# The second layer's first modulation and norm, and the final norm, made inside the stages before them

### What does this kernel compute?

```python
def trunk_layer(x, cvec, ...):
    sh1, sc1, gt1, sh2, sc2, gt2 = modulation(cvec, w_mod, b_mod)   # silu(cvec) @ w_mod + b_mod
    h = rmsnorm(x, g_norm1) * (1 + sc1) + sh1
    zin = h @ w_in
    # attention, bidirectional state space scan (SSD), convolution branch, each projected
    x = x + gt1 * ((g_a * o_attn + g_s * o_ssd + g_c * o_conv) @ w_out)
    h2 = rmsnorm(x, g_norm2) * (1 + sc2) + sh2
    return x + gt2 * peer(h2)        # 128 gathered expert rows (u and v) a token

for l in range(2):
    x = trunk_layer(x, ...)
y = rmsnorm(x, g_final)
```

### What was edited?

In the first layer the SSD stage makes four more modulations, of the second layer's chunks 0 to 3 (numbered 12 to 15), after units 7 to 10; gate 3 of the first branch is made with gate 2 before unit 4's product. The second layer no longer has its first stage. In the last tile's expert loop the norm of tiles 0 and 1 is made at batch 2, the modulation columns at batch 4, their transposes at batches 5 and 6; tile 2 follows after the last batch. In the second layer the same place makes the final norm and the stores. The chunks loaded ahead are three, of the input projection, each as soon as its ring buffer has been read for the last time; the order of row buffers in the last 50 gathers is changed for that.

```diff
-LATE_ATTENTION, LATE_SSD, LATE_BRANCHES = [4, 5], [6, 7, 8, 9, 10], [11]
-LATE_UNITS = [0, 3, 6, 11]
-GATES_BEFORE = {0: (0, 1), 4: (2,), 7: (3,)}
+LATE_ATTENTION, LATE_BRANCHES = [4, 5], [11]
+NEXT = [12, 13, 14, 15]
+def late_ssd(l):
+    return [6, 7, 8, 9] + (NEXT if l + 1 < DEPTH else []) + [10]
+def late_units(l):
+    return [0, 3, 6, 7, 8, 9, 10, 11] if l + 1 < DEPTH else [0, 3, 6, 11]
+def gates_before(l):
+    return {0: (0, 1), 4: (2, 3)} if l + 1 < DEPTH else {0: (0, 1), 4: (2,), 7: (3,)}
...
-while len(ROW_OF) < T * SLOTS:
+while len(ROW_OF) < T * SLOTS - 50:
     ROW_OF += [0, 1, 6, 7, 2, 3, 8, 9, 4, 5, ROW_C]
-ROW_OF = ROW_OF[:T * SLOTS - 10] + [9, ROW_C, 4, 5, 6, 7, 0, 1, ROW_E, ROW_C]
+ROW_OF = ROW_OF[:T * SLOTS - 50]
+ROW_OF += ([0, 1, 6, 7, 2, 3, 8, 9, 4, 5, ROW_C, ROW_E] * 5)[:50]
+NORM_AT, NMODT_AT, NN1_AT = 2, 4, (5, 6)
...
-def expert_order():
+def next_order(l, b):
+    if b == NORM_AT:
+        yield "NORM", None, (0, 1)
+    if l + 1 < DEPTH:
+        if b == NMODT_AT:
+            yield "NMODT", None, None
+        if b in NN1_AT:
+            yield "NN1", NN1_AT.index(b), None
+def expert_order(l):
...
+            if t == T - 1:
+                yield from next_order(l, b)
         yield "OUT", t, None
+    yield "NORM", None, (T - 1,)
+    if l + 1 < DEPTH:
+        yield "NN1", T - 1, None
...
-AHEAD = RING + 1
+AHEAD = RING
+AHEAD_CHUNKS = [W_GLU, W_GLU + 1, W_GLU + 2]
...
     def load_ahead(self, sp, l):
+        places = [self.place(("big", W_PQ + k // 2 - 1)) // CHUNK if 2 <= k < 10 else None for k in range(ROWS)]
         for n in range(AHEAD):
-            assert self.chunks[n] == ("big", W_MOD + n)
-            src = self.io["w_big"][bass.ds(l, 1), W_MOD + n].rearrange("a p n -> p (a n)")
+            done = max(i for i in range(T * SLOTS) if places[ROW_OF[i]] == n)
+            sp.wait_ge(self.S["v_done"], done // BATCH + 1)
+            src = self.io["w_big"][bass.ds(l, 1), AHEAD_CHUNKS[n]].rearrange("a p n -> p (a n)")
...
+            def next_norm(tiles):          # ScalarE
+                if tiles[0] == T - 1:
+                    nc.scalar.activation(st[:, 62:63], K.eps, ACT.Sqrt)
+                for t in tiles:
+                    act.wait_ge(S["x_out"], t + 1)
+                    nc.scalar.activation(K.hn[:, t, :], K.x[:, t, :], ACT.Square, accum_out=st[:, 56 + t:57 + t]).then_inc(S["next_sq"], 1)
...
             if l + 1 < DEPTH:
-                sp.wait_ge(S["v_done"], T * NB - 1)
+                sp.dma_start(nmods[0:2, :], io["mod_scratch"][:, 0:FIRST * 512]).then_inc(S["next_rows"], 16)
                 K.load_ahead(sp, l + 1)
+            else:
+                sp.dma_start(gf, io["g_final"].to_broadcast([P, D])).then_inc(S["next_rows"], 16)
+                for t in range(T):
+                    sp.wait_ge(S["next_h"], t + 1)
+                    sp.dma_start(io["y"][t * P:(t + 1) * P, :], yf[t]).then_inc(S["stores"], 16)
...
     for l in range(DEPTH):
-        modulate_and_norm(K, l)
+        K.begin(l)
+        if l == 0:
+            modulate_and_norm(K, l)
...
-    final_norm(K)
```

More of the change, by code:

```diff
@@ L155, in ssd_order @@
             yield "AB1", units[i]
-        if i in LATE_UNITS:
-            yield "MOD", LATE_SSD[1 + LATE_UNITS.index(i)]
+        if i in late_units(l):
+            yield "MOD", late_ssd(l)[1 + late_units(l).index(i)]
         if i >= 1:
             u = units[i - 1]
-            for m in GATES_BEFORE.get(i - 1, ()):
+            for m in gates_before(l).get(i - 1, ()):
                 yield "GATE", m
@@ L196, in modulation @@
         G.add(("mod", n), by)
-        use(("big", W_MOD + n), ("mod", n))
-    for what, i in first_norm_order():
+        use(mod_chunk(n), ("mod", n))
+    for what, i in first_norm_order() if l == 0 else ():
         if what == "mod":
@@ L245, in plan @@
             use(("ukv", 0), (step, h))
-    for n in LATE_SSD[:1]:
+    for n in late_ssd(l)[:1]:
         modulation(n, "act")
@@ L256, in plan @@
     G.add(("cb", 1), "dve")
-    for step, u in ssd_order():
+    for step, u in ssd_order(l):
         if step == "MOD":
@@ L297, in plan @@
     G.rotate(range(6))
-    for step, t, i in expert_order():
+    for step, t, i in expert_order(l):
+        if step == "NMODT":
+            G.add(("nmodT", 0), "dve")
+        if step == "NN1":
+            G.add(("nn1", t, 0), "act")
+            G.add(("nn1", t, 1), "dve")
         if step == "PQ":
@@ L501, in __init__ @@
         self.nc, self.io = nc, io
-        self.G, self.chunks, self.last, self.acc_before = plan()
-        self.extra = self.chunks.index(("big", W_PQ + 1))
+        self.begin(0)
         self.C = nc.alloc_sbuf_tensor("consts", [P, N_CONST], F32)
@@ L527, in __init__, with begin @@
         self.sums = nc.dram_tensor("sums_scratch", (2, 96, P), F32, kind="Internal").ap()
+    def begin(self, l):
+        self.layer, self.loaded, self.pe_at, self.takes = l, 0, 0, {"act": 0, "dve": 0, "norm": 0}
+        self.G, self.chunks, self.last, self.acc_before = plan(l)
+        self.extra = self.chunks.index(("big", W_PQ + 1))
     def at(self, off, *shape):
@@ L552, in place @@
         n = self.chunks.index(chunk)
-        beside = n == self.extra or (self.layer and n == RING)
-        return (RING if beside else self.turn(n) % RING) * CHUNK
+        return (RING if n == self.extra else self.turn(n) % RING) * CHUNK
     def turn(self, n):
@@ L775, in scales, with turn, until @@
     def scales(n):
-        return n in (8, 9)
+        return n in (8, 9, 14, 15)
+    def turn(self, n):
+        return late_all(self.K.layer).index(n)
+    def until(self, n):
+        return late_all(self.K.layer)[:self.turn(n) + 1]
     def load_bias(self, sp, l, n):
         K = self.K
-        if n > FIRST:
-            sp.wait_ge(K.S["mod_done"], n - FIRST)
+        if self.turn(n):
+            sp.wait_ge(K.S["mod_done"], self.turn(n))
         rows = K.io["mod_rows"]
-        sp.dma_start(self.bias, rows[bass.ds(l, 1), n * 512:(n + 1) * 512].to_broadcast([2, 512])).then_inc(K.S["bias_landed"], 16)
+        own, m = l + n // 12, n % 12
+        sp.dma_start(self.bias, rows[bass.ds(own, 1), m * 512:(m + 1) * 512].to_broadcast([2, 512])).then_inc(K.S["bias_landed"], 16)
         if self.scales(n):
-            g = 7 * D + (n - 8) * 512
-            sp.dma_start(self.gain, rows[bass.ds(l, 1), g:g + 512].to_broadcast([2, 512])).then_inc(K.S["bias_landed"], 16)
+            g = 7 * D + (n - 8) * 512 if n < 12 else 6 * D + (n - 14) * 512
+            sp.dma_start(self.gain, rows[bass.ds(own, 1), g:g + 512].to_broadcast([2, 512])).then_inc(K.S["bias_landed"], 16)
     def store(self, sp, n):
         K = self.K
-        sp.wait_ge(K.S["mod_done"], n - FIRST + 1)
-        sp.dma_start(K.io["mod_scratch"][:, n * 512:(n + 1) * 512], self.r).then_inc(K.S["mod_stored"], 16)
+        m = n % 12
+        sp.wait_ge(K.S["mod_done"], self.turn(n) + 1)
+        sp.dma_start(K.io["mod_scratch"][:, m * 512:(m + 1) * 512], self.r).then_inc(K.S["mod_stored"], 16)
     def take(self, act, n):
@@ L806, in finish @@
         K.wait_taken(pool, ("mod", n))
-        pool.wait_ge(K.S["bias_landed"], 16 * sum(1 + self.scales(i) for i in range(FIRST, n + 1)))
+        pool.wait_ge(K.S["bias_landed"], 16 * sum(1 + self.scales(i) for i in self.until(n)))
         ins = K.nc.gpsimd.tensor_tensor(self.r, self.r, self.bias, ALU.add)
@@ L810, in finish @@
             ins.then_inc(K.S["mod_biased"], 1)
-            pool.wait_ge(K.S["mod_biased"], n - 7)
+            pool.wait_ge(K.S["mod_biased"], sum(self.scales(i) for i in self.until(n)))
             ins = K.nc.gpsimd.tensor_tensor(self.r, self.r, self.gain, ALU.mult)
@@ L819, in spread, with norm_act_stats @@
     return bass.AP(tensor=t.tensor, offset=v * D, ap=[[0, P], [6 * D, 2], [1, D]])
-def norm_act_stats(K, act, sq, which, before=0):
+def norm_act_stats(K, act, sq):
     nc, S = K.nc, K.S
@@ L826, in norm_act_stats, with norm_stats_dve @@
         if t:
[L827 to L835, removed]
-    nc, S = K.nc, K.S
[L838 to L842, removed]
+            act.wait_ge(S["first_sq"], t)
+        nc.scalar.activation(sq, K.x[:, t, :], ACT.Square, accum_out=K.st[:, t:t + 1]).then_inc(S["first_sq"], 1)
+    act.wait_ge(S["first_var"], 1)
+    nc.scalar.activation(K.st[:, 3:6], K.st[:, 0:3], ACT.Sqrt).then_inc(S["first_sqrt"], 1)
+def norm_stats_dve(K, dve):
+    nc, S = K.nc, K.S
+    s = K.st[:, 0:3]
+    dve.wait_ge(S["first_sq"], 3)
+    nc.vector.tensor_scalar(s, s, 1.0 / D, EPS, ALU.mult, ALU.add).then_inc(S["first_var"], 1)
+    dve.wait_ge(S["first_sqrt"], 1)
+    r = K.st[:, 3:6]
     dve.wait_ge(S["dve_step"], K.dve_steps(nc.vector.reciprocal(r, r)))
@@ L976, in _ @@
         def _(sp):
+            if l:
+                K.loaded = AHEAD
+                sp.dma_start(K.vec[:, :], io["vecs"][bass.ds(l, 1)].rearrange("a p n -> p (a n)")).then_inc(S["loads2"], 16)
```

(100 more changed lines are left out.)

92 lines of the change are left out of this document (41 added, 51 removed).

### What does the profiler show before the change?

One profiled execution on the slowest core, in us unless ns is written; L12 is line 12 of the kernel. 1 busy time (PEld: TensorE's weight loads), 2 busy tenths in 40 slices (PEclk: granted clock), 3 DMA queues, 4 the chain that ended last, 5 costly groups with the idle time before them and its releaser, 6 DMA issues. The chain is left out here.

```text
span 3522.7 us, 41764 instructions
## 1 busy us (share of the span) xinstructions
PE 2721.0 (77%) x15518; PEld 1227.8 (35%) x15518; DVE 2085.1 (59%) x4857; ACT 829.0 (24%) x1940; POOL 978.9 (28%) x868
## 2 busy tenths in 40 slices
PE   7999899998656556656589999999986565566654
PEld 4555655565211101111055556555642111011110
DVE  4975641167696776555469566311766957765554
ACT  1126740032222111111111266300322221111111
POOL 0000410013445444444200004000244454444442
PEclk8999999998766665565699999999986676666656
DMA  5231542349999999999942315323599999999997
GB/s 221 101 112 67 200 166 110 138 160 414 420 417 420 421 417 416 418 421 421 399 164 99 113 72 217 143 96 133 227 420 420 411 420 421 416 417 416 421 421 301
DMA packets 135067, 1022.30 MB, mean 290 GB/s; under 512 B 15296, under 2 KB 17024, under 8 KB 25292
## 3 DMA queue, kind: packets, MB, share of 16 engines
q0 software_dynamic: 110592, 805.36, 55.3%
q1 hardware_dynamic: 20400, 201.50, 14.9%
q10 hardware_dynamic: 3872, 12.78, 1.0%
HBM read 1015.48 MB, written 4.10 MB: 289 GB/s over the span
## 5 line engine op out<-in xcount | busy, mean ns | idle before, releaser
L2420 DVE CUSTOM_DVE_ANT_0 arena<-arena 128x1024 f32<-128x1024 f32 x768 | 927.7, 1224 | 568.0 <-DMA arena<-in_experts_dram,arena 564.6
L2007 POOL DMA_INDIRECT arena<-in_experts_dram,arena x768 | 871.0, 1134 | 1216.3 <-PE bank L2228 879.2
L2228 PE MATMUL bank<-arena 128*32 128x512 f32 x3072 | 645.7, 987 | 703.4 <-DVE arena L2432 703.4
L2051 ACT COPY arena<-bank 128x512 f32<-128x512 f32 x544 | 298.1, 593 | 951.0 <-PE bank L2150 911.8
L2228 PEld LDWEIGHTS bank<-arena 128*32 128x32 f32 x3072 | 109.7, 151 | 1129.5 <-DVE arena L2432 879.3
L2150 PE MATMUL bank<-hn,consts 32*32 32x512 f32 x2240 | 319.4, 738 | 0.0
L899 DVE SCALAR_TENSOR_TENSOR arena<-arena,vec 128x399 f32<-128x399 f32 (+1 forms) x576 | 315.3, 624 | 0.0
L1003 PE MATMUL bank<-hT,arena 128*128 128x384 f32 x896 | 295.1, 493 | 10.0 <-PEq L662 10.0
L1684 PE MATMUL bank<-hT,arena 128*128 128x384 f32 x768 | 256.1, 487 | 0.0
L1003 PEld LDWEIGHTS bank<-hT,arena 128*128 128x128 f32 x896 | 172.5, 193 | 130.5 <-issue 15.0
L1847 DVE TENSOR_TENSOR arena<-bank,arena 128x384 f32<-128x384 f32 x32 | 17.8, 557 | 299.9 <-PE bank L1684 299.9
(11 more groups left out here) (273 smaller groups left out, 2829.0 us busy)
## 6 DMA issues: line engine op xcount, KB each, us to landing
arena<-in_w_big_dram SPq DMA_DIRECT2D x84, 2048.0 KB, 8.8
arena<-sums_scratch ACTq DMA_DIRECT2D x24, 512.0 KB, 4.7
arena<-in_experts_dram,arena POOLq DMA_INDIRECT x768, 15.3
arena<-mod_scratch SPq DMA_DIRECT2D x8, 1024.0 KB, 12.9
arena<-in_w_uq_dram SPq DMA_DIRECT2D x6, 768.0 KB, 4.6
arena<-in_w_ukv_dram SPq DMA_DIRECT2D x2, 1024.0 KB, 4.8
arena<-in_h0T_dram SPq DMA_DIRECT2D x2, 1024.0 KB, 5.6
out_new_state_dram<-arena SPq DMA_DIRECT2D x8, 256.0 KB, 3.2
```

The costliest lines, as they stand in the source:

```text
L2007: nc.gpsimd.indirect_dma_start(row(k), None, io["experts"], bass.IndirectOffsetOnAxis(ap=ei[:, t % 2, column(t, n):column(t, n) + 1], axis ...
L2051: K.took(nc.scalar.copy(spread_h[:, SPREAD_PLACES[place], c * 512:(c + 1) * 512], K.bank(name)[:, :]), name)
L2228: mm = nc.tensor.matmul(K.ps[ACC[c]][32 * a:32 * a + 32, :], Z[:, j % 2, a, 28 - 4 * r:60 - 4 * r], rw[:, D + c * 512:D + (c + 1) * 512], ...
L2420: nc.vector.tensor_tensor_reduce(out=U_rows, in0=U_rows, in1=spread_h[:, SPREAD_PLACES[spread_places()[n_use][0]], :], scale=1.0, scalar=0 ...
```

### What were the times without the change?

| what | value |
|---|---|
| median of the runs | 3520.26 us |
| the profiled execution's span | 3522.7 us |
| TensorE busy | 2721.0 us (77%) |
| VectorE busy | 2085.1 us (59%) |
| ScalarE busy | 829.0 us (24%) |
| GpSimd busy | 978.9 us (28%) |
| DMA over the span | 1022.30 MB, 290 GB/s mean, 411 to 421 GB/s in the full slices of the expert stages |
| software DMA queue (the gathers) | 805.36 MB, 55.3% of 16 engines' span |
| the four loads ahead for layer 2 issued at | 1748.39 us |
| SSD stage of the first layer, its units on TensorE | about 395 to 455 us |

### What happened to the run time?

New time over old: 1.002, so close to no change.

The changed kernel took 3530.21 us (median of 13 runs, 3524.29 to 3533.61), the kernel before 3521.3 us (13 runs, 3513.66 to 3528.32). The ratio is 1.002, interval 1.0012 to 1.0027: slower by 0.2%. The prediction was 3508 us, in 3500 to 3515.

A forecast was written before the change was run, and what follows sets the result against it. Limits: dependent chains between layers and at the end, gathers in the last tile, mostly TensorE in the first layer's SSD stage. -19 - 7 + 6 + 2 + 5 = -13 us, from 3520.3 to 3507, cautiously 3508, range 3500 to 3515 us.

The forecast's parts named there:

- The chain between the layers: From x ready to the second layer's first projection matmul, 25.5 us: about 6.5 us would be left, so 19 us go.
- The end: From x ready at 3508.7 to the last scaling's end: about 3 us in place of 10.3, so 7 us go.
- The price of the four modulations: First layer's SSD stage: four modulations of 1.93 us on TensorE, 7.7 us, some in gaps, taken as 6 us given back.
- their serial round: SSD stage: the modulations' round through ScalarE, GpSimd and the store, serial and at every unit, costs 2 us more.
- The loads ahead: First layer's last gathers: two chunks issued ten us earlier share the DMA engines with six gathered rows, costing 5 us.
- The strongest way to the other side: Serial round stalls ScalarE's decays at six SSD units by 3 us each, early loads delay gathers 10 us: +8, 3528 us.

### Why was the prediction wrong?

**The main cause.** The change moved DMA transfers into two stretches that had little room for them: 8 MB into the first layer's SSD stage, where the DMA engines were already 0.90 busy from 431 to 450 us before, and 6.3 MB beside the last gathered rows, which set the time there. It also put two blocks of matmuls in a row where the other engines wait for them. Taking out the chains between the layers and at the end won 25 us; the first layer's SSD stage gave back 18.5 and the tail of its gathers 13.4. With the four modulations left out, the gate at its old place and the early loads at their old moment, the kernel took 3502.4 us, and both stages were back at their old lengths (64.9 for 65.3 us, 975.3 for 975.2).

**The chain between the layers: right.** The prediction took 19 us off it. It went from 26.7 to 8.5 us, 18.2 less. **The end: right.** 7 us were predicted, and 6.9 came: one tile's square and scaling in place of three of each.

**The price of the four modulations: the failed step.** The prediction priced them at 6 us of TensorE (four groups of 1.93 us) and 2 us of their serial round, 8 in all, and gave no price to their 8 MB of weights. It was the other way round. With the matmuls and the round kept and only the loads left out, the SSD stage fell from 83.8 to 74.5 us and the kernel to 3520.1 us; with matmuls and round left out as well the stage was 73.2 and the kernel 3519.5. The loads cost 9.3 us, all the rest 1.3. TensorE's busy time in the stage shows where the matmuls went: 63.5 us without them and 69.4 with them, while its idle time fell from 9.8 to 5.6. The wide view of stretches of the changed kernel shows why (stretch, us, busy time of each engine, TensorE clock, DMA share, GB/s):

```profile
391.00:410.00 19.00, 14.64 (x135) 11.53 (x134) 12.60 (x12) 16.71 (x52) 15.46 (x12) 0.89 0.60 223
410.00:422.00 12.00, 12.00 (x34) 6.74 (x33) 5.23 (x7) 5.02 (x15) 3.26 (x3) 0.89 0.11 45
422.00:458.00 36.00, 30.96 (x437) 22.84 (x436) 25.93 (x32) 19.59 (x61) 17.96 (x13) 0.95 0.95 365
458.00:475.00 17.00, 10.82 (x167) 7.81 (x167) 9.53 (x12) 6.49 (x19) 11.03 (x8) 0.97 0.82 306
```

The page before shows 200 and 166 GB/s in the two slices that this stage lies in, and that looks like room. But the room lies in the wrong place: from 410 to 422 us the DMA engines are nearly idle (share 0.11), since the ring of three buffers can't take the next chunk before the gates have let go of theirs. The DMA queue's own waits in the stage have it:

```profile
SPq L637 <- PE bank L1754: 11.7, 1, 11.7
```

Then nine chunks are issued from 422.4 to 471.2 us, and what the stage needs beside them is late. The view of transfers from 422 to 475 us (16.13 MB on the SyncE queue in it):

```profile
arena<-in_w_big_dram SPq DMA_DIRECT2D x9, 2048.0 KB, 9.3
arena<-sums_scratch ACTq DMA_DIRECT2D x4, 512.0 KB, 10.5
```

In the kernel before, the small loads of the decay sums landed in 3.3 us, as the median from 408 to 458 us:

```profile
arena<-sums_scratch ACTq DMA_DIRECT2D x4, 512.0 KB, 3.3
```

One of these four was issued at 432.73 us, right after three weight loads, and it took long before the change too (the view of 432.5 to 434 us):

```profile
arena<-sums_scratch ACTq DMA_DIRECT2D x1, 512.0 KB, 11.9
```

ScalarE waited for the small loads and for the 4 KB stores of the modulations, and VectorE for ScalarE. Its waits in the SSD stage of the changed kernel:

```profile
ACT arena L869 <- DMA mod_scratch<-arena: 11.1, 4, 5.3
ACT arena L1575 <- DMA arena<-sums_scratch: 10.1, 3, 6.3
```

The sums are loaded from ScalarE's queue and the weights from SyncE's, and that did not keep them apart: 3.3 us to landing for a small load alone, 11.9 among three weight loads, in one stage of the kernel before. The Trainium skill says so (DMA: Bandwidth & Descriptors, Issuing engines are not separate DMA queues): transfers started by different engines run on the same 16 DMA engines and interleave. The trace agrees, 11.9 us for 3.3.

The slow loads of the sums are not the modulations' doing alone. With the modulations left out and the pair of gates kept, they still took 10.2 us (median of four) in the row of chunks that follows the pair, and ScalarE waited 12.7 us for them, more than the 10.1 of the changed kernel. What came with the modulations' own loads are TensorE's waits for weights (6.4 us, none without the loads) and the longer waits of ScalarE for the stores (11.1 us, 5.3 without the loads).

The rival that the weights are only issued too late gained nothing: with the loads issued right after the matmuls wherever the buffer was free, TensorE waited less for weights (3.6 us for 6.4), ScalarE more for the stores (13.7 us for 11.1), and the kernel took 3531.2 us with the stage at 83.8. A share of up to some 4 us isn't excluded, since TensorE's clock was lower in that trace's stage (0.88 for 0.93) and its matmuls took 4.3 us longer.

**Gate 3 beside gate 2: not priced at all.** The prediction left this line of the diff out. With the modulations left out and the pair kept, the stage took 73.2 us; with gate 3 back before unit 7 (and the early loads held back, which act 1,300 us later), 64.9. That is 8.3 us for no added work, in two traces; 5.1 us of it are idle time of TensorE, and 3.2 are matmuls that ran longer. VectorE's waits for TensorE fell from 11.2 to 1.2 us. In the changed kernel the pair holds TensorE for 11.2 us between two units, and GpSimd shows it:

```profile
411.14 11.23 PE L1754 MATMUL bank<-hT,arena 128*128 128x384 f32 x32
...
422.21 1.89 PE L1645 MATMUL bank<-arena 128*128 128x64 f32 x16
...
425.96 1.49 POOL L1503 TENSOR_TENSOR arena<-arena 128x512 f32<-128x512 f32 x1 [11.95 <-PE bank L1658]
```

One gate of 5.3 us hides behind the other engines' work, two in a row do not. The gate went there so that the ring buffer that it reads is free for the new chunks, so this is a price of the modulations too, paid through the ring; no run tried the modulations with the gate elsewhere.

**The loads ahead: the mechanism was right, the size was not.** The prediction gave the early loads 5 us of delay of the gathers; it was 13.4. It counted two chunks, and took half of the ten microseconds by which they start earlier, with one row late by 1.2 us as its only source. That row says little: the old loads met just one or two outstanding rows. The view of transfers of the changed kernel from 1759 to 1768 us, where both queues have work and the DMA engines are full (packets, MB, share of 16 engines), has the true split:

```profile
q1 hardware_dynamic: 177, 2.64, 68.9%
q0 software_dynamic: 167, 1.20, 31.9%
```

Both queues sent about the same number of packets, but a packet of the loads carries 2.64 MB / 177 = 14.9 KB and one of the gathers 1.20 MB / 167 = 7.2 KB. So the loads take two thirds, and all three chunks had landed (1780.6 us) before the last two rows were used (1781.5 and 1784.0). 6.29 MB at the 421 GB/s of the full slices are 14.9 us, near the 13.4 measured. The engines weren't full to the end, though: from 1777 to 1784 us their share was 0.09, while the last rows were still on their way. What held those is not shown. With the loads held back to their old moment the stage took 974.5 us and the kernel 3513.8 us. The five traces with early loads have 985.7 to 988.6 us for the stage, the three with late ones 974.5 to 975.3. The Trainium skill has the rule (DMA: Bandwidth & Descriptors, Queues, rings and completion order): each DMA engine takes turns between its queues packet by packet. The trace agrees, 177 packets against 167; the bytes then follow the size of a packet.

**A small term left out.** The final gain's row and two of three output tiles, 0.5 MB each, now travel during the second layer's gathers. Its dots lag those of before by 11.6 us ahead of the first of these transfers, 12.9 after it and 15.2 after the other two, 3.6 us in all, which is 1.57 MB at 421 GB/s. In every run with this part of the change the stage was 976.4 to 977.8 us long, 974.2 before. This rests on the traces alone; no run took it out by itself.

**The strongest way to the other side** was named as stalls of the serial round (18 us) and gathers held back by 10 us, for 3528 us. The time came out there, and the second half of it is what happened; the first half was not, since the round and its matmuls without the loads cost about 1.3 us. That the number agrees is luck: the weights' loads and the pair of gates, which it didn't name, stand in for the stalls.

**What stays uncertain.** Each stage length is from one trace, and the SSD stage of unchanged code moved by up to 2.5 us between runs (81.3 and 83.8; 64.7 and 67.3 in the second layer). The 1.3 us of matmuls and round is within that. The 9.3 and 13.4 are not, and the kernel times bear them out (10.2 us less without the loads, 16.5 less with the late loads). The 8.3 us of the gate have only their two traces, which were the slowest run of one kernel and the fastest of the other; the kernel times leave between 0.6 and 7 us for it. Whether the four modulations cost less in another place wasn't tried; with them kept, the lowest time measured is the 3513.8 us.

### What carries over to other kernels?

Work that is moved into a stage with idle engines has to be priced in bytes as well as in instructions: find the DMA share over the very stretch, not the slice of the page, and ask which ring buffer must be freed, by whom and when, for the bytes to flow. Here a prefetch into a stage that is bound by gathers delayed them by nearly its whole transfer time (13.4 of 14.9 us) and gained nothing, since nobody waited for it later; start it when the last gather is about to land. And matmuls spread singly between dependent steps can be nearly free where a block of them in a row is not.

### What did the runs show of the hardware?

- Between a queue of plain loads and one of indirect gathers the DMA engines shared by packets, not bytes: in 9 us 177 packets to 167, 2.64 MB to 1.20.
- A load of 0.5 MB took 3.3 us to land by itself and 11.9 us among three loads of 2 MB that another engine had issued.
- A store of 4 KB became a wait of up to 5.3 us for ScalarE when 2 MB loads were in flight, and of up to 3.5 us with four of these loads left out.
- Issuing the loads ahead of each store cost 27 us, since a load that waits for its buffer holds everything behind it in the same queue.
